# A fused decoder trunk: an eighth of the gathered v rows moved from TensorE to ScalarE and GpSimd, and the gate rows built at their use

## The chip, the cores and the metric

The kernel runs on one core of a Trainium2 chip. The metric is the device time of one execution in microseconds (us), smaller is better. A core has five engines that run their own instruction streams in order and meet through semaphores: TensorE (PE, matmuls; PEld is its weight loads), VectorE (DVE), ScalarE (ACT), GpSimd (POOL) and SyncE (SP, which issues transfers). GpSimd issues the gathers here. SBUF is the on-chip memory of 128 partitions, PSUM the accumulator memory of 8 banks of 128 x 512 float32.

## The reference, cut to what matters

There are two layers over 256 tokens of width 1024, everything in float32. Each layer adds two gated sums to the residual stream x: a token mixing (two attentions and one recurrent head group), and a retrieval layer in which every token picks 128 of 16384 single-neuron experts. The gates g_m and g_f are vectors of 1024 columns, the same for all tokens.

```
mix = jnp.concatenate([y_a, y_b, y_c], axis=-1) @ w_out[l]
x = x + g_m[:, None] * mix
...
act  = jnp.einsum('thkd,td->thk', u, hc)          # u = u_tab[eidx]
coef = gate * jax.nn.gelu(act, approximate=False)
vsel = jnp.take(v_tab, eidx, axis=0)
peer = jnp.einsum('thk,thkd->td', coef, vsel)     # 128 rows of 1024 for each token
x = x + g_f[:, None] * peer
```

## The kernel before, in words

**Tiles and phases.** Tokens stand on the 128 partitions, so there are two token tiles, and four phases of the retrieval (2 layers x 2 tiles). A phase has 128 row steps. Row step k gathers, for each of the 128 tokens, its k-th expert as 2048 numbers (1024 of u, then 1024 of v), which is 1 MB, into one of nine slots of `ringmem`. `POOL` issues these gathers in order of k, and gather k waits until the slot of row k - 9 is free.

**A row.** VectorE multiplies the u half with the token's h (held in PSUM) and sums it into `dots` (L1418). Two rows are a pair, n. ScalarE applies gelu (L1015), VectorE multiplies by the softmax gate to get `coef` (L1431), and ScalarE writes one 128 x 128 diagonal matrix of each row's coefficients (L1023, function `diagonals`). TensorE multiplies each diagonal with the row's v half and accumulates in the PSUM banks 0 and 1 (`acc`, L760, function `weigh`). A row is two products 128x512, each of which the trace shows as two records. Their last one frees the slot. After 128 rows VectorE multiplies `acc` with the gate row and adds it to x (`add_sum`, L1439 and L1440).

**Mixing beside the rows.** Phase ph runs beside the token mixing of tile ph + 1, cut into 79 segments. A table of costs (`COST`, `pace()`) fixes between which pairs each segment's instructions stand, the same table for each engine. Mixing 0 has no rows beside it. It runs beside the modulation matrices (L1052, on VectorE, whose 48 transfers use the same nine slots). The last phase has almost nothing beside it. Segments 2 to 28 are the input projection, 29 to 44 attention and the blockwise triangular inverse, 45 to 50 the recurrent state and its normalisation, 51 to 55 the output product, 57 to 74 the queries and scores.

**Gate rows.** A gate is stored as a column for every 128 of its values. To have it as a row on all partitions, ScalarE writes four diagonals (L783, `gate_diag`), TensorE multiplies a matrix of ones with them into a PSUM bank (L736, `gate_row`), and ScalarE copies 512 columns to `grow` in SBUF (L789, `gate_copy`). This is done once for each half. For g_m it stands in segments 46 to 48, with the diagonals in `hT` and bank 4 for the result. For g_f it stands in segments 75 to 77, with the diagonals in `hm` and bank 6. The second half's product can only start when the first half's copy has left the bank.

Of the kernel before, what the change touches and what calls it, by code (L numbers as in the profile page):

```python
# [6 lines left out]
ALU = mybir.AluOpType  # L7
# [91 lines left out]
def pace():  # L99

    total, done, out = sum(COST), 0, [-1] * TICKS
    for n, w in enumerate(COST):
# [15 lines left out]
       "y_out": 1, "y_sb": 1, "o_var": 1, "o_sd": 1, "y_var": 1, "y_sd": 1, "mix_ready": 1, "g_diag": 4, "g_out": 4, "g_sb": 4, "wo_out": 4, "wo_taken": 2, "x_mixed": 1,  # L118
# [19 lines left out]
def trunk(nc, x, c, final_norm_g, ada_pairs, w_groups, w_pieces, param_cols, param_rows, lora_w, subkeys_t, peer_uv,  # L138
# [4 lines left out]
    with ExitStack() as ctx:  # L143
# [15 lines left out]
        for n in ("const_in", "pcol_in", "c_in", "x_in", "c_ready", "mod_ready", "w_in0", "w_in1", "we0", "we1", "we2",  # L159
                  "lora_in", "small_in", "ln_in", "sk_in", "gain_in", "stored", "dve_step", "score_used", "idx_ready",  # L160
                  "gate_max", "gate_exp", "dots_done", "gelu_out", "coef_ready", "diag_ready", "hrep_out", "sums_taken",
                  "x_done", "fss", "fsd", "final", "eps_set"):
# [21 lines left out]
        grow = sb("grow", [P, D])  # L184
# [80 lines left out]
        gdiag = (hT[:, 0:4, :], hm[:, 0:512].rearrange("p (a c) -> p a c", a=4))  # L265
# [12 lines left out]

        def st_at(i, n):

            return 3 * (i // NT) + 2 * (i % NT) + n

        def g_at(i, n):

            return n if i == 0 else 2 + 4 * (i - 1) + n
# [8 lines left out]
        with nc.Block() as block:  # L294
# [60 lines left out]
            def _(pool):  # L355
# [5 lines left out]
                rows = peer_uv.rearrange("a e d -> (a e) d")  # L361
                for k in range(PHASES * SEL):
                    if k % TOPK == 0:
                        pool.wait_ge(s["idx_ready"], k // TOPK + 1)
# [5 lines left out]
                                                 ).then_inc(row_landed[q % RING], 16)  # L370

            @block.tensor
            def _(pe):
                def mixing(i):
# [34 lines left out]
                    def lora_in():  # L409
                        pe.wait_ge(s["lora_in"], 16 * (i + 1))  # L410
                        pe.wait_ge(s["thsg"], at("thsg", i, 1))
                        if i:
                            pe.wait_ge(s["g_sb"], g_at(i, 0))
                            pe.wait_ge(s["q_sb"], at("q_sb", i, 0))
                        for b in range(2):
# [241 lines left out]
                    for seg in range(2, SEGMENTS):  # L657
# [39 lines left out]
                        elif seg == 46:  # L697
                            state_next(0)
                            gate_row(g_at(i, 0), gdiag[0], bank[4], ("u_sb", at("u_sb", i, 1)))
                        elif seg == 47:  # L700
                            state_sum(1)
                            gate_row(g_at(i, 1), gdiag[0], bank[4], ("g_sb", g_at(i, 1)))
# [4 lines left out]
                        elif seg == 50:  # L707
                            pe.wait_ge(s["mix_ready"], at("mix_ready", i, 1))
                            pe.wait_ge(s["o_taken"], at("o_taken", i, NU))
                            turn(1, (("g_sb", g_at(i, 2)), ("sa_sb", at("sa_sb", i, 2))))  # L710
                        elif 51 <= seg <= 54:
# [3 lines left out]
                            out_product(seg - 51)  # L715
                        elif seg == 56:
# [9 lines left out]
                        if i and seg == 75:  # L726
                            gate_row(g_at(i, 2), gdiag[1], bank[6], ("q_sb", at("q_sb", i, 7)))
                        elif i and seg == 76:
                            gate_row(g_at(i, 3), gdiag[1], bank[6], ("g_sb", g_at(i, 3)))
# [825 lines left out]
```

## Time and profile before

| What | us |
|---|---|
| Median of 3 runs (lowest, highest) | 1921.21 (1920.2, 1927.48) |
| The profiled execution, its own time | 1921.61 |
| Span of its trace | 1919.8 |
| TensorE matmul busy | 1627.2 |
| VectorE busy | 1429.6 |
| ScalarE busy | 656.2 |
| GpSimd busy | 514.3 |

The busy times are of one execution and overlap each other. The share of the 16 DMA engines that is busy stands in the profile as a fraction, where about 1.01 is what a stretch shows that has no gap in it.

### The profile page before, as it was taken

The page shows a single profiled execution, that of the slowest core. Times are in us where ns is not written, and L with a number is a line of the kernel's source. Part 1 is how long each engine was busy: PE and PEld are TensorE (multiplying, and loading weights), DVE is VectorE, ACT ScalarE, POOL GpSimd, SP SyncE. Part 2 cuts the span into 40 slices and gives each one's busy share as a digit, 9 for nine tenths or more (in the row PEclk, how much of TensorE's full clock was granted, in tenths as well). Part 3 has the DMA queues.
Part 4 walks back from the last instruction along what each step waited for, and adds up shares of the span by engine and source line. Part 5 has one row for each costly group of instructions (what it writes and reads, how often), then busy time and mean ns, then how long its engine had stood idle before and what let it go on. Part 6 is the DMA issues. An engine that isn't in the chain of part 4 may idle for free.

```text
span 1919.8 us, 20976 instructions
## 1 busy us (share of the span) xinstructions
PE 1627.2 (85%) x6868; PEld 1017.1 (53%) x6868; DVE 1429.6 (74%) x3407; ACT 656.2 (34%) x1591; POOL 514.3 (27%) x564
## 2 busy tenths in 40 slices
PE   0768686998999997998999998998999998887786
PEld 0757674564556664564665664654565663333332
DVE  5768578866998666867997757868987758777754
ACT  1222123433543333433642334334642333222222
POOL 2000003222232332232232232222223333433331
PEclk9888688999999999999999999999999998999999
DMA  9963688998799999999799999998799999999995
GB/s 392 407 275 115 235 326 329 405 406 333 257 364 383 421 422 399 408 414 353 274 392 390 420 421 401 401 418 296 268 375 407 420 421 418 421 421 421 420 419 245
DMA packets 96989, 706.08 MB, mean 368 GB/s; under 512 B 10992, under 2 KB 11504, under 8 KB 13296
## 3 DMA queue, kind: packets, MB, share of 16 engines
q0 software_dynamic: 80640, 587.24, 76.6%
q1 hardware_dynamic: 16240, 117.50, 15.1%
q8 instruction: 55, 0.90, 0.2%
q14 instruction: 54, 0.44, 0.1%
HBM read 703.64 MB, written 1.05 MB: 367 GB/s over the span
## 4 chain that ended last, share of the span: by engine, by line
PE 44%; DVE 30%; DMA 18%; issue 5%; ACT 3%; POOL 0%; DVEq 0%; ACTq 0%; POOLq 0%
PE psum L760 24%; DMA ringmem<-in_peer_uv_dram,eidx 13%; DVE ringmem L1418 7%; PE psum L401 6%; PE psum L636 4%; DMA W<-in_w_groups_dram 3%; PE psum L623 3%; DMA ringmem<-in_ada_pairs_dram 2%; PE psum L404 2%; DVE ringmem L1052 2%; DVE W L1182 1%; PE psum L736 1%; ACT diag L1023 1%; DVE attn L1192 1%; DVE ast L1193 1%
## 5 line engine op out<-in xcount | busy, mean ns | idle before, releaser
L760 PE MATMUL psum<-ringmem,diag 128*128 128x512 f32 x2048 | 974.4, 623 | 124.8 <-ACT diag L1023 124.5
L368 POOL DMA_INDIRECT ringmem<-in_peer_uv_dram,eidx x512 | 488.6, 954 | 1132.3 <-PE psum L760 1086.5
L1418 DVE SCALAR_TENSOR_TENSOR ringmem<-ringmem,psum 128x1024 f32<-128x1024 f32 x512 | 613.2, 1220 | 176.6 <-DMA ringmem<-in_peer_uv_dram,eidx 162.9
L760 PEld LDWEIGHTS psum<-ringmem,diag 128*128 128x128 f32 x2048 | 391.2, 199 | 594.0 <-issue 413.0
L1023 ACT ACTIVATE diag<-K,coef 128x128 f32<-128x128 f32 x512 | 176.3, 392 | 255.3 <-DVE coef L1431 255.2
L401 PE MATMUL psum<-hT,W 128*128 128x128 f32 x1344 | 170.0, 284 | 44.3 <-DVE hT L1144 20.4
L401 PEld LDWEIGHTS psum<-hT,W 128*128 128x128 f32 x1344 | 166.8, 200 | 68.7 <-issue 41.4
L1015 ACT ACTIVATE coef<-dots 128x2 f32<-128x2 f32 x256 | 51.8, 202 | 369.6 <-DVE ringmem L1418 365.0
L1052 DVE SCALAR_TENSOR_TENSOR ringmem<-ringmem,diag 128x1024 f32<-128x1024 f32 x96 | 115.8, 1224 | 23.2 <-DMA pcols<-in_param_cols_dram 13.4
L636 PEld LDWEIGHTS psum<-hT,W 128*128 128x128 f32 x1024 | 123.3, 197 | 11.7 <-issue 7.7
L636 PE MATMUL psum<-hT,W 128*128 128x128 f32 x1024 | 126.1, 281 | 2.3 <-ACT hT L809 2.3
L1431 DVE SCALAR_TENSOR_TENSOR coef<-coef,ginv,gexp 128x2 f32<-128x2 f32 x256 | 56.7, 221 | 74.8 <-ACT coef L1015 68.5
L1015 ACT ACT_TABLE_LOAD x80 | 102.6, 1283 | 1.4
L359 POOL DMA_DIRECT2D ringmem<-in_ada_pairs_dram x48 | 25.5, 537 | 242.5 <-DVE ringmem L1052 241.7
L854 ACT ACTIVATE attn<-attn,ast 128x128 f32<-128x128 f32 (+1 forms) x64 | 28.7, 449 | 122.9 <-DVE ast L1194 122.9
L623 PE MATMUL psum<-W,hT 128*128 128x256 f32 x256 | 60.6, 394 | 2.0 <-issue 2.0
L623 PEld LDWEIGHTS psum<-W,hT 128*128 128x128 f32 x256 | 50.4, 198 | 15.9 <-issue 9.1
L383 PE MATMUL psum<-K,hm 128*128 128x128 f32 x96 | 15.4, 313 | 39.1 <-ACT hm L804 27.6
L985 ACT ACTIVATE ar<-psum 128x256 f32<-128x256 f32 x32 | 12.3, 383 | 103.9 <-PE psum L636 97.4
L404 PE MATMUL psum<-W,hT 128*128 128x260 f32 (+1 forms) x128 | 40.9, 465 | 6.0 <-DMA W<-in_w_groups_dram 6.0
L1165 DVE TENSOR_TENSOR W<-psum,K 128x512 f32<-128x512 f32 x24 | 16.6, 691 | 37.2 <-PE psum L471 36.7
L1418 DVE DVE_READ_ACCUMULATOR ringmem<-ringmem,psum 128x1 f32 x512 | 42.3, 83 | 0.0
(245 smaller groups left out, 1652.1 us busy)
## 6 DMA issues: line engine op xcount, KB each, us to landing
ringmem<-in_ada_pairs_dram POOLq DMA_DIRECT2D x48, 1024.0 KB
W<-in_w_pieces_dram SPq DMA_DIRECT2D x48, 1024.0 KB
W<-in_w_groups_dram SPq DMA_DIRECT2D x24, 1536.0 KB
W<-in_w_groups_dram SPq DMA_DIRECT2D x12, 1024.0 KB
ringmem<-in_peer_uv_dram,eidx POOLq DMA_INDIRECT x512
W<-in_w_groups_dram SPq DMA_DIRECT2D x4, 1040.0 KB
attn<-in_subkeys_t_dram SPq DMA_DIRECT2D x4, 1024.0 KB
K<-in_consts_dram SPq DMA_DIRECT2D x1, 1546.0 KB, 19.1
```

The costliest lines, as they stand in the source:

```text
L368: nc.gpsimd.indirect_dma_start(slot(k), None, rows, bass.IndirectOffsetOnAxis(ap=eidx[:, ph % 2, m:m + 1], axis=0)).then_inc(row_landed[q ...
L401: mm = nc.tensor.matmul(group_bank(g)[:, j * P:(j + 1) * P], wt[:, k, j * P:(j + 1) * P], hT[:, k, :], start=(k == 0), stop=(k == KD - 1))
L404: mm = nc.tensor.matmul(group_bank(g)[:, 0:w], hT[:, k, :], wt[:, k, 0:w], start=(k == 0), stop=(k == KD - 1))
L623: mm = nc.tensor.matmul(bank[6 + j // 2][:, (j % 2) * 256:(j % 2 + 1) * 256], hT[:, k, :], wpiece[j % 3][:, k, :], start=(k == 0), stop=(k ...
L636: mm = nc.tensor.matmul(bank[6 + h % 2][:, a * P:(a + 1) * P], wpiece[j % 3][:, k, a * P:(a + 1) * P], hT[:, k, :], start=(k == 0), stop=( ...
L760: mm = nc.tensor.matmul(acc[:, q], diag[:, k % DIAGS, :], slot(k)[:, D:][:, q], start=(k % SEL == 0), stop=(k % SEL == SEL - 1), skip_grou ...
L854: ins = nc.scalar.activation(sc[:, n % 2, a, 0:nk], sc[:, n % 2, a, 0:nk], exp, bias=ast[:, n % 2, a:a + 1], scale=DIFF_SCALE if kind == " ...
L1015: nc.scalar.activation(coef[:, q], dots[:, q], gelu).then_inc(s["gelu_out"], 1)
L1023: ins = nc.scalar.activation(diag[:, k % DIAGS, :], ident, ACT.Copy, scale=coef[:, j:j + 1])
L1052: ins = v.scalar_tensor_tensor(out=u, in0=u, scalar=1.0, in1=crow, op0=ALU.mult, op1=ALU.mult, accum_out=MC[:, l, SECTIONS[r // KD], r % K ...
L1418: ins = v.scalar_tensor_tensor(out=u, in0=u, scalar=1.0, in1=hrep, op0=ALU.mult, op1=ALU.mult, accum_out=dots[:, j:j + 1])
L1431: step(v.scalar_tensor_tensor(out=coef[:, q], in0=coef[:, q], scalar=ginv[:, ph % 2, h:h + 1], in1=gexp[:, ph % 2, m * BATCH:(m + 1) * BAT ...
```

## The change

**The v rows.** Row k with k mod 8 = 5 no longer goes through TensorE. ScalarE multiplies its v half with the coefficient, in place in the slot, instead of writing a diagonal. GpSimd adds the slot to a new SBUF sum `accv` and then frees the slot. The first such row of a phase (k mod 128 = 5) is written to `accv` by ScalarE itself, so there are 64 such rows, 4 of them without an add. GpSimd does the add of row k just ahead of gather k + 9, which needs its slot. `add_sum` adds `acc` and `accv` first.

**The gate rows.** `grow` and its copies are gone. ScalarE writes all eight diagonals of a gate to the part of `tm` that is free by then, TensorE builds the whole row in two banks, and VectorE reads it there. For g_m that is after the second quarter of the output product, in banks 4 and 5. VectorE copies each half to `hm` ahead of the multiplication, since the other operand is in PSUM too. For g_f it is at the end of the queries, in banks 6 and 7, where the row stays until `add_sum`.

```diff
-       ... "g_diag": 4, "g_out": 4, "g_sb": 4, ...
+       ... "g_diag": 2, "g_out": 2, ...
-        grow = sb("grow", [P, D])
+        accv = sb("accv", [P, D])
-        gdiag = (hT[:, 0:4, :], hm[:, 0:512].rearrange("p (a c) -> p a c", a=4))
+        gdiag = tm[:].rearrange("p g k c -> p (g k) c")[:, 0:KD, :]
+        def on_gpsimd(k):
+            return k % 8 == 5
...
+                def weigh(k):
+                    pool.wait_ge(s["v_weighed"], k // 8 - k // SEL)
+                    nc.gpsimd.tensor_tensor(accv[:], accv[:], slot(k)[:, D:], ALU.add).then_inc(freed(k)[0], 1)
+                    pool.wait_ge(*freed(k))
+
                 for k in range(PHASES * SEL):
+                    if k >= RING and on_gpsimd(k - RING) and (k - RING) % SEL != 5:
+                        weigh(k - RING)
...
@@ TensorE
-                            gate_row(g_at(i, 0), gdiag[0], bank[4], ("u_sb", at("u_sb", i, 1)))
...
-                            gate_row(g_at(i, 1), gdiag[0], bank[4], ("g_sb", g_at(i, 1)))
...
                             out_product(seg - 51)
+                            if seg == 52:
+                                gate_row(g_at(i, 0), 4)
...
-                def gate_row(nth, src, dst, bank_free):
+                def gate_row(nth, b):
                     pe.wait_ge(s["g_diag"], nth + 1)
-                    pe.wait_ge(s[bank_free[0]], bank_free[1])
-                    for j in range(4):
-                        mm = nc.tensor.matmul(dst[:, j * P:(j + 1) * P], ones[:], src[:, j, :], start=True, stop=True)
+                    for k in range(KD):
+                        mm = nc.tensor.matmul(bank[b + k // 4][:, k % 4 * P:(k % 4 + 1) * P], ones[:], gdiag[:, k, :],
+                                              start=True, stop=True)
...
                     for k in range(n * BATCH, (n + 1) * BATCH):
+                        if on_gpsimd(k):
+                            continue
...
@@ ScalarE, diagonals(n)
+                        if on_gpsimd(k):
+                            if k % SEL == 5:
+                                if k >= SEL:
+                                    act.wait_ge(s["sums_taken"], k // SEL)
+                                w = nc.scalar.activation(accv[:], slot(k)[:, D:], ACT.Copy, scale=coef[:, j:j + 1])
+                                w.then_inc(freed(k)[0], 1)
+                            else:
+                                nc.scalar.activation(slot(k)[:, D:], slot(k)[:, D:], ACT.Copy, scale=coef[:, j:j + 1]
+                                                     ).then_inc(s["v_weighed"], 1)
+                            continue
                         ins = nc.scalar.activation(diag[:, k % DIAGS, :], ident, ACT.Copy, scale=coef[:, j:j + 1])
...
@@ VectorE, add_mix(half) and add_sum(ph)
-                        dve.wait_ge(s["g_sb"], g_at(i, half + 1))
-                        step(v.tensor_tensor(hm[:, q], bank[6 + half][:, :], grow[:, q], ALU.mult), "wo_taken")
+                        dve.wait_ge(s["g_out"], g_at(i, 1))
+                        step(v.tensor_copy(hm[:, q], bank[4 + half][:, :]))
+                        step(v.tensor_tensor(hm[:, q], bank[6 + half][:, :], hm[:, q], ALU.mult), "wo_taken")
...
-                    step(v.tensor_tensor(hm[:], acc, grow[:], ALU.mult), "sums_taken")
+                    dve.wait_ge(*freed((ph + 1) * SEL - 3))
+                    step(v.tensor_tensor(hm[:], acc, accv[:], ALU.add), "sums_taken")
+                    dve.wait_ge(s["g_out"], g_at(ph + 1, 2) if ph + 1 < PHASES else g_at(PHASES, 1))
+                    step(v.tensor_tensor(hm[:], psum[:, 6 * 512:8 * 512], hm[:], ALU.mult))
```

TensorE's rows before, in phase 0 around the state update of mixing 1 (L585 to L597 the state, L736 the gate products, L760 row products of a pair, L607 to L614 the recurrent output):

```order
L595 MATMUL psum<-tm 128x128
L597 MATMUL psum<-AL,tm 128x128
L736 MATMUL psum<-hT,ones 128x128 x4
L585 MATMUL psum<-ST,T 128x128 x3
L736 MATMUL psum<-hT,ones 128x128 x4
L760 MATMUL psum<-ringmem,diag 128x512 x4
L607 MATMUL psum<-ST,lora 128x128 x2
```

And the same engine now, first that place (from the state update to the recurrent output), and then, behind the "...", the output product (L640) where the gate row (L751) now stands. The row products are L777:

```order
L612 MATMUL psum<-tm 128x128
L614 MATMUL psum<-AL,tm 128x128
L602 MATMUL psum<-ST,T 128x128 x3
L777 MATMUL psum<-ringmem,diag 128x512 x2
L624 MATMUL psum<-ST,lora 128x128 x2
...
L777 MATMUL psum<-ringmem,diag 128x512 x2
L640 MATMUL psum<-W,hT 128x256 x8
L751 MATMUL psum<-tm,ones 128x128 x8
L777 MATMUL psum<-ringmem,diag 128x512 x4
L640 MATMUL psum<-W,hT 128x256 x8
```

The two gate products left the stretch between state and recurrent output and stand as one group of eight between quarters two and three of the output product; a pair that holds a row of GpSimd has two products 128x512 in place of four.

ScalarE's rows before, at the same place of phase 0 (L783 gate diagonals, L789 gate copies, L1023 row diagonals, L1015 gelu):

```order
L783 ACTIVATE hT<-K,MC 128x128 x4
L789 ACTIVATE grow<-psum 128x512
L783 ACTIVATE hT<-K,MC 128x128 x4
L1023 ACTIVATE diag<-K,coef 128x128 x2
L1015 ACTIVATE coef<-dots 128x2
L779 ACT_TABLE_LOAD
L779 ACTIVATE gexp,gsum<-gexp 128x16
L789 ACTIVATE grow<-psum 128x512
```

ScalarE's rows now, from just ahead of that place to the eviction of the turned output (L971). L1044 are row diagonals, L1041 is the weighing of a v half in its slot, L1024 gelu, L961 the root of the variance, L800 the gate diagonals:

```order
L1044 ACTIVATE diag<-K,coef 128x128
L1041 ACTIVATE ringmem<-ringmem,coef 128x1024
L1024 ACTIVATE coef<-dots 128x2
...
L961 ACTIVATE small<-small,stat 128x6
L1044 ACTIVATE diag<-K,coef 128x128 x2
L1024 ACT_TABLE_LOAD
L1024 ACTIVATE coef<-dots 128x2
L800 ACTIVATE tm<-K,MC 128x128 x4
L1044 ACTIVATE diag<-K,coef 128x128 x2
L1024 ACTIVATE coef<-dots 128x2
L971 ACTIVATE hT<-psum 128x512
L800 ACTIVATE tm<-K,MC 128x128 x4
```

ScalarE no longer has a gate copy that waits for TensorE between its row instructions, and every fourth pair has one diagonal and one 128x1024 multiplication in place of two diagonals.

## Rows read from the trace of the kernel before

**Rows 1.** Stretches of the span: busy time of each engine, TensorE clock, DMA share

```profile
core 0: us, PE busy (x) PEld busy (x) DVE busy (x) ACT busy (x) POOL busy (x), PEclk, DMA share, GB/s
0.00:304.00 304.00, 193.12 (x1180) 172.90 (x1180) 211.99 (x459) 62.83 (x150) 36.67 (x59) 0.85 0.74 288
304.00:450.00 146.00, 126.36 (x572) 81.38 (x572) 106.50 (x266) 55.28 (x124) 39.15 (x40) 0.92 0.98 394
450.00:575.00 125.00, 114.66 (x484) 68.01 (x484) 115.62 (x279) 62.49 (x142) 35.92 (x38) 0.99 0.84 312
575.00:755.00 180.00, 163.47 (x700) 103.57 (x701) 120.05 (x292) 60.43 (x154) 50.81 (x54) 0.96 1.00 411
755.00:890.00 135.00, 127.09 (x582) 81.05 (x581) 101.84 (x249) 50.59 (x116) 37.87 (x40) 0.97 0.98 392
890.00:1000.00 110.00, 100.94 (x435) 61.60 (x434) 101.31 (x265) 57.70 (x134) 32.20 (x34) 0.97 0.89 334
...
1178.00:1310.00 132.00, 123.61 (x567) 79.42 (x567) 98.33 (x240) 48.93 (x113) 35.94 (x38) 0.97 0.97 389
1310.00:1420.00 110.00, 103.09 (x447) 62.61 (x446) 103.15 (x252) 59.22 (x130) 30.02 (x32) 0.97 0.84 307
...
1590.00:1895.00 305.00, 240.20 (x495) 97.73 (x496) 220.94 (x519) 76.08 (x217) 111.97 (x119) 0.93 1.01 420
1895.00:1920.00 25.00, 12.65 (x35) 5.52 (x33) 9.48 (x15) 7.41 (x19) 0.00 (x0) 0.88 0.19 80
```

**Rows 2.** VectorE's waits in 480 to 570 us

```profile
DVE T L1375 <- PE psum L572: 0.4, 1, 0.4
DVE coef L1431 <- ACT coef L1015: 0.3, 1, 0.3
```

**Rows 3.** Groups by line, whole span: busy us, mean ns, idle before

```profile
L760 PE MATMUL psum<-ringmem,diag 128*128 128x512 f32 x2048 | 974.4, 623 | 124.8 <-ACT diag L1023 124.5
L1023 ACT ACTIVATE diag<-K,coef 128x128 f32<-128x128 f32 x512 | 176.3, 392 | 255.3 <-DVE coef L1431 255.2
L368 POOL DMA_INDIRECT ringmem<-in_peer_uv_dram,eidx x512 | 488.6, 954 | 1132.3 <-PE psum L760 1086.5 <-DVE ringmem L1052 25.5 <-issue 20.3
L1310 DVE RECIPROCAL T<-T 128x384 f32<-128x384 f32 x4 | 10.2, 2553 | 0.1
L804 ACT ACTIVATE hm<-xs,stat 128x1024 f32<-128x1024 f32 x8 | 9.1, 1142 | 9.8 <-DVE stat L1076 9.8
L789 ACT ACTIVATE grow<-psum 128x512 f32<-128x512 f32 x16 | 9.5, 592 | 44.6 <-PE psum L736 44.6
```

**Rows 4.** The chain around the gate row of mixing 1 (start us, us, what)

```profile
577.13 2.02 PE psum L736 x8
...
579.66 1.27 ACT hT L783 x4
...
580.98 2.04 PE psum L736 x8
583.03 3.43 PE psum L760 x8
```

**Rows 5.** VectorE's waits in 570 to 600 us

```profile
DVE hm L1235 <- PE psum L614: 3.9, 1, 3.9
```

**Rows 6.** The chain at the end of the kernel

```profile
1878.48 15.11 DMA ringmem<-in_peer_uv_dram,eidx
...
1896.77 1.17 PE psum L736 x8
...
1899.20 10.58 PE psum L760 x24
...
1911.12 1.24 DVE xs L1440
```

**Rows 7.** VectorE groups with two SBUF operands, 450 to 575 us

```profile
L1431 DVE SCALAR_TENSOR_TENSOR coef<-coef,ginv,gexp 128x2 f32<-128x2 f32 x18 | 4.0, 222 | 0.9 <-ACT coef L1015 0.3
L1211 DVE SCALAR_TENSOR_TENSOR attn<-attn,ast 128x256 f32<-128x256 f32 x6 | 2.9, 485 | 0.2
```

More of the change, by code:

```diff
@@ L283, in g_at @@
         def g_at(i, n):
-            return n if i == 0 else 2 + 4 * (i - 1) + n
+            return n if i == 0 else 1 + 2 * (i - 1) + n
         def group_bank(g):
@@ L370, in _ @@
                                                  ).then_inc(row_landed[q % RING], 16)
+                for k in range(PHASES * SEL - RING, PHASES * SEL):
+                    if on_gpsimd(k):
+                        weigh(k)
             @block.tensor
@@ L725, in mixing @@
                             query(*divmod(seg - QRY0, 2))
[L726 to L729, printed above, removed]
-                def gate_row(nth, src, dst, bank_free):
+                        if i and seg == 77:
+                            pe.wait_ge(s["q_sb"], at("q_sb", i, PH))
+                            gate_row(g_at(i, 1), 6)
+                def gate_row(nth, b):
                     pe.wait_ge(s["g_diag"], nth + 1)
-                    pe.wait_ge(s[bank_free[0]], bank_free[1])
-                    for j in range(4):
-                        mm = nc.tensor.matmul(dst[:, j * P:(j + 1) * P], ones[:], src[:, j, :], start=True, stop=True)
+                    for k in range(KD):
+                        mm = nc.tensor.matmul(bank[b + k // 4][:, k % 4 * P:(k % 4 + 1) * P], ones[:], gdiag[:, k, :],
+                                              start=True, stop=True)
                     mm.then_inc(s["g_out"], 1)
                 def last_gate():
-                    for n in range(2):
-                        yield 75 + n
-                        gate_row(g_at(PHASES, n), gdiag[1], bank[6],
-                                 ("g_sb", g_at(PHASES, n)) if n else ("q_sb", at("q_sb", PHASES, 0)))
+                    yield 77
+                    pe.wait_ge(s["x_done"], PHASES - 1)
+                    gate_row(g_at(PHASES, 0), 6)
                 def place_h(ph):
@@ L779, in gate_exp, with gate_diag @@
                     nc.scalar.activation(e, e, exp, accum_out=gsum[:, i % 2, h:h + 1]).then_inc(s["gate_exp"], 1)
-                def gate_diag(l, section, half, dst):
-                    for j in range(4):
-                        ins = nc.scalar.activation(dst[:, j, :], ident, ACT.Copy,
-                                                   scale=MC[:, l, section, 4 * half + j:4 * half + j + 1])
-                    ins.then_inc(s["g_diag"], 1)
-                def gate_copy(nth, half, src):
-                    act.wait_ge(s["g_out"], nth + 1)
-                    nc.scalar.activation(grow[:, half * 512:(half + 1) * 512], src, ACT.Copy).then_inc(s["g_sb"], 1)
+                def gate_diag(l, section, half):
+                    for k in range(4 * half, 4 * half + 4):
+                        ins = nc.scalar.activation(gdiag[:, k, :], ident, ACT.Copy, scale=MC[:, l, section, k:k + 1])
+                    if half:
+                        ins.then_inc(s["g_diag"], 1)
                 def mixing(i):
```

48 lines of the change are left out of this document (23 added, 25 removed).

## The prediction

> **What bounds the kernel now.** I read the stretches first [rows 1], since the whole-span shares (TensorE 85%, VectorE 74%) mix stages with different limits. A stretch whose transfers have no gap shows a DMA share of 1.01, so 1.01 less the share, times the length, is the time in which the transfers were not the limit. No stretch can win more than that unless it moves fewer bytes, and the change moves the same bytes. After the first 304 us there are four kinds of stretch:
>
> - A, projection (304 to 450, 755 to 890, 1178 to 1310): TensorE busy 87 to 94%, DMA share 0.97 to 0.98. Missing are 146 x 0.03 + 135 x 0.03 + 132 x 0.04 = 13.8 us.
> - B, attention (450 to 575, 890 to 1000, 1310 to 1420): DMA share 0.84, 0.89, 0.84. Missing are 125 x 0.17 + 110 x 0.12 + 110 x 0.17 = 53 us. TensorE is at 92 to 94% here too, but VectorE is at 92 to 94% as well, and its own waits tell who leads: in the 90 us from 480 it waited 0.7 us in all for another engine [rows 2]. The few per cent that are left are the steps between instructions. B is VectorE's.
> - D, output product and queries (575 to 755, then the same at 1000 to 1178 and 1420 to 1590): share 1.00, so 0.01 x 528 = 5.3 us missing.
> - E, the last phase (1590 to 1895): share 1.01 for 305 us, nothing missing.
>
> The first 304 us hold no rows and the last 25 us have few transfers. I take them apart by their chains.
>
> **TensorE loses 64 rows.** A pair is 3.43 us [rows 4], a row 1.72, so 64 rows are 110 us of matmul work; that is the size the change aims at. Where does it count?
> - E: nothing. The transfers set the pace there, TensorE is idle for a fifth of it.
> - D: below the 5.3 us, taken together with the gate rows.
> - B: nothing, because VectorE leads and its rows stay.
> - A: GpSimd issued 40 + 40 + 38 = 118 gathers in it [rows 1], so some 15 rows leave, 25 us of TensorE. But the transfers can only give back 13.8 us. What is missing there comes partly from TensorE being full, partly from dependent steps at the stage's ends. Between 0 and 13.8 I take half: -7 us.
>
> **ScalarE.** A diagonal is 0.39 us; scaling 128x1024 is 1.14 us as L804 does it [rows 3]. 60 + 4 rows cost 64 x 0.75 = 48 us more, and 16 copies of 0.59 go (9.5 us). ScalarE is busy for half of B and less elsewhere, and the pair's remaining diagonal is signalled ahead of the long multiplication, so TensorE gets it no later. Cost 0. Without that cover it would be 0.75 us for each such row, and gelu of the next pair is what queues behind it.
>
> **GpSimd.** 60 adds of 128x1024 with two SBUF inputs. No row shows this engine computing. From below, VectorE does such an add in 1.24 us (L1440) [rows 6]; from above, the dearest elementwise operation of the trace is the reciprocal, 2.55 us for 384 columns, or 6.8 us for 1024 [rows 3]. I take 2.5 us, twice VectorE's, since it is the same kind of add and the engine is not VectorE. The GPSIMD Engine Reference of the Trainium skill, section 3.1 (elementwise, side by side), has 4497 ns for such an add of 2048 columns, so an estimate of 2.25 us; the sum would come out the same.
> Queued behind an add is gather k + 9 and those after it. Before, that gather starts when TensorE frees the slot, 1.72 us after the slot of row k - 1. Now it starts after that gather's issue (0.95) and the add (2.5), so some 1.7 us later, once in eight rows. A gather takes 15.1 us from issue to landing in E [rows 6] while one row's transfer takes about 305 / 119 = 2.6 us, so six stand in the queue and a delay of 1.7 us (even 6.0) is hidden. Eight gathers and an add are 7.6 + 2.5 us in the 20 us that eight rows take. Cost 0.
> VectorE beside an add: in B every 0.1 us of VectorE is 0.1 us of the kernel. GpSimd issued 38 + 34 + 32 gathers there, so 13 adds fall into B. Nothing in this trace shows the two engines in each other's way, L1211 takes 485 ns whatever GpSimd does [rows 7], but neither does GpSimd compute in it. Ends: 0, and 13 x 2.5 = 33 us if each add stops VectorE for its whole length. I take 5, nearer the end that has a row.
>
> **Gate rows.** On the chain of mixing 1 the row of g_m goes product, copy, diagonals, product: from 577.13 to 583.03, 5.9 us in which TensorE has little else to do than wait for ScalarE's second diagonals; eight such records take 2.02 us here and 1.17 at the end of the kernel [rows 4, 6]. All of it leaves this place. At the new place stand 16 records, 2.3 us at the shorter of the two durations, and a copy of 128x512 on VectorE, 0.6 us by half of L1440, ahead of each of the two multiplications.
> - Mixing 0, where no transfer covers this part (share 0.74 in the mean): 5.9 - 2.3 - 0.6, so -3 us.
> - Mixings 1 to 3, in D: VectorE waited 3.9 us for the output behind it [rows 5], but D has only 5.3 us to give in all three. With the rows' relief I take -4 us.
> - Rows of g_f: in stretches that the transfers fill, 0.
>
> **The end.** ScalarE's gate copies held up a pair of diagonals; from 1899.20 TensorE works off six rows in 10.58 us [rows 6]. Now one row of the six (k = 509) is an add beside them, and the hold-up is gone. That is worth up to 1.7 us, but the last pair can't be multiplied before it has landed, and I take 0.4. Against it stands one more VectorE operation of 1.24 us in `add_sum`. Net +1 us. The other three `add_sum` are hidden by transfers.
>
> **Sum.** -7 (A) + 5 (B) - 4 (D) - 3 (mixing 0) + 1 (end) = -8 us on the 1921.6 us of the profiled execution, whose span is 1919.8 and which is 0.4 us above the median of the three runs: 1913.5 us. Ends of this case: -14 + 0 - 5 - 3 to -3 + 8 - 2, or about 1900 to 1922. What a measurement of this kernel can tell from no change is about 0.5%, 9.6 us, so the forecast lies within it, close to its edge at 1911.6.
>
> **Rivals.**
> 1. TensorE does lead in A and nothing stands in VectorE's way. For it: TensorE at 87 to 94% in A, and L760 as the largest group of all with 974.4 us [rows 3]. Against it: the DMA share. Then A gives its 14 to 25 us, D its 5, mixing 0 its 3, the end takes 1: 21 to 32 us less, 1890 to 1900.
> 2. VectorE is stopped by each add (the other side). The place is B. Of VectorE's operations with two SBUF inputs, L1431 and L1211 alone start 24 times in the 125 us [rows 7]; with the 16 of smaller groups of the same view that is 0.32 each us, so an add of 2.5 us meets one in half of the cases and then holds it for 1.5 us, 0.8 us in the mean, 13 x 0.8 = 10 us: that gives 1918 to 1919, no change. If each add stops it fully, 33 us: 1921.6 - 13 + 33 = 1941. It decides from 13 x 1.8 us on: with 1.8 us lost by each add in B the kernel is 0.5% slower. SBUF — State Buffer of the Trainium skill, section "Who interferes with whom", has a VectorE operation with two SBUF inputs blocked until a GpSimd one that reads SBUF has ended; by that rule it is the 10 us. The row operation L1418 has its second input in PSUM and would pass. The trace of before cannot show it.
> 3. The relief does nothing, the transfers and VectorE hold all of it: -3 (mixing 0) + 1 + 5: 1924, no change.
>
> **Chances.** Forecast 0.42, of which half lies below 1911.6; rival 1 0.20; rival 2 in its mild form 0.13, in its full form 0.15; rival 3 0.10. Faster by over 0.5%: 0.21 + 0.20 = 0.41. Slower: 0.15 and 0.02 from mishaps of the others, 0.17. Within: 0.42. The range from 1894 to 1936 leaves out the outer half of rival 1 and of rival 2's full form.
>
> **What the profile after would show.** In A a TensorE busy share that falls by some 8 points with the DMA share rising towards 1.01; if the stretch is as long as before, the transfers held it. In B VectorE still above 90% with waits near zero; L1211, L1123 or L1431 with a longest duration far above 485, 700 and 222 ns would be rival 2. GpSimd's add by its own row. The gate products once, of 16 records, behind the second quarter of the output product, and no copy to `grow`. In E the same 2.6 us for each row. It would be wrong if the adds took over 6 us, or if B shortened: then VectorE was not its bound.

## The result, and the profile after

| | median (lowest to highest), us |
|---|---|
| Before, 20 runs | 1920.44 (1915.35 to 1928.06) |
| Changed, 20 runs | 1928.53 (1923.34 to 1933.85) |
| Ratio | 1.0042, 95% interval 1.003 to 1.0054 |

The kernel is 8 us slower where 8 us less was forecast. The profiled execution has a span of 1928.1 us, 8.3 more than before. Row k starts at the same place of the program in both kernels, so the start of VectorE's row operation k cuts the span into stages that can be compared. A is rows 0 to 48, 128 to 176 and 256 to 304; B is 48 to 80, 176 to 208 and 304 to 336; D is 80 to 128, 208 to 256 and 336 to 392; E is 392 to 511; the end is all from row 511. I worked this table out from those starts in the profiled execution of each kernel (us):

```
kernel                row 0   A      B      D      E      end
before                307.4  498.5  322.6  474.1  300.9  16.3
changed               312.4  489.1  337.2  471.9  300.1  17.5
e1_gates_only         316.7  496.5  322.1  475.2  300.2  17.5
e3_tiny               312.6  477.7  325.4  469.6  301.3  17.5
e4_write_only         318.2  484.6  330.1  468.6  301.8  17.5
e5_timed              317.3  480.2  329.2  469.6  301.5  19.2
e6_filler             309.3  493.7  333.6  471.0  300.0  17.5
e7_timed_filler       309.5  481.1  327.4  470.0  301.5  19.2
e8_timed_filler_end   308.7  482.5  327.3  469.3  301.4  19.2
e9_adds_alone         312.7  497.7  328.2  478.8  299.8  17.5
```

Changed less before: +5.0 up to row 0, -9.4 in A, +14.6 in B, -2.2 in D, -0.8 in E, +1.2 at the end, in sum +8.3 with rounding.

Each line of the table is one execution, so it is coarser than the medians. The profiled execution of e3_tiny (1905.97 us) lies 5.2 us below that kernel's median, and its span is 23.9 us below the changed kernel's where the medians differ by 17.4. e6_filler and the changed kernel have the same program from row 0 on, and differ by 4.6 us in A and 3.6 us in B.

The same stages in stretches, first the three of A in the kernel before (these bounds differ from those of [rows 1]; the columns are the same):

```profile
307.00:473.00 166.00, 146.34 (x638) 91.27 (x639) 123.36 (x300) 63.63 (x143) 44.56 (x47) 0.94 0.96 384
735.00:901.00 166.00, 148.90 (x641) 91.60 (x639) 124.90 (x304) 63.48 (x145) 44.43 (x47) 0.95 0.98 393
1159.00:1326.00 167.00, 149.62 (x643) 92.34 (x642) 125.30 (x300) 63.57 (x143) 44.37 (x47) 0.95 0.97 388
```

Then the changed kernel: the three of A, and the first of B, D, and E.

```profile
312.00:470.00 158.00, 135.87 (x613) 85.98 (x613) 127.04 (x299) 68.13 (x143) 55.32 (x51) 0.93 0.99 405
737.00:904.00 167.00, 140.36 (x621) 87.57 (x622) 133.50 (x307) 68.87 (x147) 58.80 (x55) 0.95 0.98 393
1163.00:1327.00 164.00, 142.47 (x620) 88.39 (x618) 130.94 (x299) 67.99 (x142) 56.32 (x53) 0.93 0.98 398
470.00:585.00 115.00, 100.95 (x429) 63.25 (x430) 103.85 (x248) 57.46 (x122) 36.47 (x34) 0.92 0.82 306
585.00:737.00 152.00, 137.26 (x614) 88.17 (x612) 109.74 (x253) 54.44 (x133) 63.28 (x56) 0.95 1.00 410
1510.00:1810.00 300.00, 234.66 (x697) 114.20 (x696) 237.20 (x555) 92.32 (x227) 139.62 (x127) 0.91 1.01 418
```

TensorE did lose its work: in A from 444.9 to 418.7 us, 26.2 us for the 18 rows that leave there. But VectorE, whose row work in A is the same, is busy for 391.5 us where it was 373.6. The page shows it for the whole span:

```profile
PE 1558.1 (81%) x6612; PEld 981.5 (51%) x6612; DVE 1496.5 (78%) x3419; ACT 696.4 (36%) x1575; POOL 660.3 (34%) x624
```

VectorE has 67 us more than before. Its new operations (a copy of 128x512 twice in each mixing, 0.70 us, and one 128x1024 more in each of four `add_sum`, 1.22 us) are 10.5 us of that. The groups by line tell where the rest is; they answer to [rows 3] and [rows 7]:

```profile
L777 PE MATMUL psum<-ringmem,diag 128*128 128x512 f32 x1792 | 898.2, 647 | 171.3 <-ACT diag L1044 171.2
L1041 ACT ACTIVATE ringmem<-ringmem,coef 128x1024 f32<-128x1024 f32 x60 | 68.0, 1134 | 0.0
L370 POOL TENSOR_TENSOR accv<-accv,ringmem 128x1024 f32<-128x1024 f32 x60 | 141.5, 2358 | 10.9 <-ACT ringmem L1041 9.6
L1453 DVE SCALAR_TENSOR_TENSOR coef<-coef,ginv,gexp 128x2 f32<-128x2 f32 x256 | 82.8, 324 | 47.3 <-ACT coef L1024 40.9 <-DVE ast L1215 0.3 <-DVE prow L1374 0.2
L1130 DVE CAST topf<-topi 128x32 f32<-128x32 uint32 x32 | 17.7, 553 | 0.2
L1230 DVE TENSOR_TENSOR ast<-ast,small 128x1 f32<-128x1 f32 x24 | 13.7, 571 | 0.8
L1440 DVE SCALAR_TENSOR_TENSOR ringmem<-ringmem,psum 128x1024 f32<-128x1024 f32 x512 | 613.0, 1220 | 165.5 <-DMA ringmem<-in_peer_uv_dram,eidx 156.6 <-PE psum L765 1.2 <-DVE coef L1453 0.2
```

GpSimd's add takes 2.36 us and ScalarE's weighing 1.13 us, near the forecast. The `coef` product was 222 ns [rows 7] and is 324 ns in the mean; the cast was 203 ns and is 553; the one-column product (L1230) was 159 ns and is 571. The row operation, whose second input is in PSUM, keeps its 1220 ns. TensorE waits 171 us for diagonals where it was 125 [rows 3]. The timeline of one `coef` beside one add (start, duration, engine, line) shows the form of it:

```profile
1586.39 2.60 DVE L1453 SCALAR_TENSOR_TENSOR coef<-coef,ginv,gexp 128x2 f32<-128x2 f32 x1 [0.27 <-ACT coef L1024]
1586.62 2.35 POOL L370 TENSOR_TENSOR accv<-accv,ringmem 128x1024 f32<-128x1024 f32 x1
1589.03 1.22 DVE L1440 SCALAR_TENSOR_TENSOR ringmem<-ringmem,psum 128x1024 f32<-128x1024 f32 x1
1589.03 0.69 ACT L1044 ACTIVATE diag<-K,coef 128x128 f32<-128x128 f32 x2 [2.67 <-DVE coef L1453]
1589.78 6.32 PE L777 MATMUL psum<-ringmem,diag 128*128 128x512 f32 x8 [2.50 <-ACT diag L1044]
```

A 0.22 us operation ends with the add, at 1588.99, and diagonals, TensorE and the next row stand behind it. VectorE and TensorE both lose. 33 of the 60 adds made a VectorE operation longer by over 0.05 us, by 59 us together; 13 of the 14 `coef` products that ran beside an add are among them.

Mixing 0 next. Its chain before (start, us, what), from VectorE's first state operation to the first operation of `add_mix`:

```profile
201.47 0.56 DVE AL L1258
...
210.92 0.45 PE psum L607 x4
...
216.53 0.57 DVE AL L1263
...
245.80 0.70 DVE hm L1272
```

And after, where L1279, L624, L1284 and L1293 are the same places:

```profile
200.55 0.56 DVE AL L1279
...
208.28 1.22 PE psum L624 x4
...
219.19 0.57 DVE AL L1284
...
241.07 1.78 PE psum L751 x16
...
249.86 0.70 DVE hm L1293
```

TensorE's timeline in between, first of before and then of after, where L585 and L602 are the state sum:

```profile
204.93 2.07 PE L736 MATMUL psum<-hT,ones 128*128 128x128 f32 x8
206.90 1.65 PE L585 MATMUL psum<-ST,T 128*128 128x128 f32 x6
208.85 2.07 PE L736 MATMUL psum<-hT,ones 128*128 128x128 f32 x8 [0.29 <-ACT hT L783]
210.71 0.66 PE L607 MATMUL psum<-ST,lora 128*128 128x128 f32 x4
```

```profile
205.98 1.65 PE L602 MATMUL psum<-ST,T 128*128 128x128 f32 x6 [1.91 <-DVE ST L1286]
208.28 1.22 PE L624 MATMUL psum<-ST,lora 128*128 128x128 f32 x4 [0.65 <-DVE AL L1279]
```

Recurrent output and next state (210.92 to 216.44 before, 208.28 to 219.10 after) take 10.8 us in place of 5.5: the first four records 1.22 us in place of 0.66 (the chain counts 0.45 of these, as they overlap the gate products). The stretch of 205 to 220 us, first of before and then of after, says why in its clock column:

```profile
205.00:220.00 15.00, 11.13 (x70) 10.38 (x70) 7.96 (x15) 2.35 (x6) 0.53 (x1) 0.73 0.64 232
205.00:220.00 15.00, 12.45 (x54) 11.74 (x54) 4.69 (x9) 0.00 (x0) 0.53 (x1) 0.50 0.52 187
```

0.50 of full speed is the lower level, 1.2 GHz. Before, the gate products and the state sum kept TensorE working from 204.93 to 210.92 but for 0.29 us, and the recurrent output ran at the higher level. Now TensorE stands still for 1.91 us while VectorE does its three steps, and for 0.65 us behind the state sum, and its clock stays at the lower level until after 219 us.

### The profile page after: what moved, and what is told of

Its sections match the earlier page's. It is cut to its first block, busy times and chain, and to the rows that moved or that the text cites. A ratio compares the mean times of both kernels' runs of the same rounds, so it can differ in the third digit from the quotient of the medians.

```text
span 1928.1 us, 20577 instructions
## 1 busy us (share of the span) xinstructions
PE 1558.1 (81%) x6612; PEld 981.5 (51%) x6612; DVE 1496.5 (78%) x3419; ACT 696.4 (36%) x1575; POOL 660.3 (34%) x624
## 3 DMA queue, kind: packets, MB, share of 16 engines
q1 hardware_dynamic: 16240, 117.50, 15.1%
## 4 chain that ended last, share of the span: by engine, by line
PE 39%; DVE 32%; DMA 19%; issue 5%; ACT 3%; POOL 1%; DVEq 0%; ACTq 0%; POOLq 0%
PE psum L777 19%; DMA ringmem<-in_peer_uv_dram,eidx 15%; DVE ringmem L1440 7%; PE psum L417 5%; PE psum L653 5%; PE psum L640 3%; DMA W<-in_w_groups_dram 2%; DMA ringmem<-in_ada_pairs_dram 2%; DVE ringmem L1073 2%; PE psum L420 2%; DVE coef L1453 1%; DVE W L1203 1%; DVE attn L1213 1%; DVE ast L1214 1%; DVE W L1202 1%
## 5 line engine op out<-in xcount | busy, mean ns | idle before, releaser
L777 PE MATMUL psum<-ringmem,diag 128*128 128x512 f32 x1792 | 898.2, 647 | 171.3 <-ACT diag L1044 171.2
L1440 DVE SCALAR_TENSOR_TENSOR ringmem<-ringmem,psum 128x1024 f32<-128x1024 f32 x512 | 613.0, 1220 | 165.5 <-DMA ringmem<-in_peer_uv_dram,eidx 156.6
L777 PEld LDWEIGHTS psum<-ringmem,diag 128*128 128x128 f32 x1792 | 352.4, 206 | 604.4 <-issue 364.4
L1044 ACT ACTIVATE diag<-K,coef 128x128 f32<-128x128 f32 x448 | 157.7, 393 | 317.6 <-DVE coef L1453 317.6
L1024 ACT ACTIVATE coef<-dots 128x2 f32<-128x2 f32 x256 | 51.8, 202 | 362.5 <-DVE ringmem L1440 361.7
L370 POOL TENSOR_TENSOR accv<-accv,ringmem 128x1024 f32<-128x1024 f32 x60 | 141.5, 2358 | 10.9 <-ACT ringmem L1041 9.6
L1453 DVE SCALAR_TENSOR_TENSOR coef<-coef,ginv,gexp 128x2 f32<-128x2 f32 x256 | 82.8, 324 | 47.3 <-ACT coef L1024 40.9
L1041 ACT ACTIVATE ringmem<-ringmem,coef 128x1024 f32<-128x1024 f32 x60 | 68.0, 1134 | 0.0
L640 PE MATMUL psum<-W,hT 128*128 128x256 f32 x256 | 60.4, 392 | 2.0 <-issue 2.0
L640 PEld LDWEIGHTS psum<-W,hT 128*128 128x128 f32 x256 | 50.1, 197 | 15.8 <-issue 9.1
```

The lines of the kernel that those rows point to most:

```text
L370: nc.gpsimd.tensor_tensor(accv[:], accv[:], slot(k)[:, D:], ALU.add).then_inc(freed(k)[0], 1)
L640: mm = nc.tensor.matmul(bank[6 + j // 2][:, (j % 2) * 256:(j % 2 + 1) * 256], hT[:, k, :], wpiece[j % 3][:, k, :], start=(k == 0), stop=(k ...
L777: mm = nc.tensor.matmul(acc[:, q], diag[:, k % DIAGS, :], slot(k)[:, D:][:, q], start=(k % SEL == 0), stop=(k % SEL == SEL - 1), skip_grou ...
L1024: nc.scalar.activation(coef[:, q], dots[:, q], gelu).then_inc(s["gelu_out"], 1)
L1044: ins = nc.scalar.activation(diag[:, k % DIAGS, :], ident, ACT.Copy, scale=coef[:, j:j + 1])
L1440: ins = v.scalar_tensor_tensor(out=u, in0=u, scalar=1.0, in1=hrep, op0=ALU.mult, op1=ALU.mult, accum_out=dots[:, j:j + 1])
```

## The experiments

"Before" was timed again on the chip of each group: 1920.41 us for the first four, 1922.57 us for the other four. The ratios are to these, and experiments of different groups are compared by them.

**e1_gates_only.** All rows on TensorE, the gate rows as changed; `add_sum` copies `acc` in place of adding `accv`.

```diff
-            return k % 8 == 5
+            return False
-                    dve.wait_ge(*freed((ph + 1) * SEL - 3))
-                    step(v.tensor_tensor(hm[:], acc, accv[:], ALU.add), "sums_taken")
+                    step(v.tensor_copy(hm[:], acc), "sums_taken")
```

> The changed kernel with no row moved: all rows stay on TensorE, only the gate rows are built at their new place, and add_sum copies the PSUM sum where the changed kernel adds the GpSimd sum to it. The output is the reference's. Theory (the gate products before kept TensorE's clock up ahead of the recurrent output of mixing 0): mixing 0 ends some 5 us later than before, as in the changed kernel (row 0 of the retrieval at 312 us against 307 us), the granted clock of 205 to 220 us is 0.5, and the whole is 4 to 7 us slower than before. Rival (the 5 us come from something that the moved rows do to the program): row 0 starts at 307 us, and the whole is within 2 us of before.

Measured: 1930.12 us, ratio 1.0044 (1.0025 to 1.0063). The gate part alone is as slow as the whole change, and slower than the 4 to 7 us that I expected. 205 to 220 us has clock 0.50 again; B is unchanged (322.1). Its row 0 is 4 us later than in the changed kernel, and this comes from ahead of any edit: in 80 to 100 us the clock was 0.74 here and 0.93 there. Whether that belongs to this kernel or to the one execution profiled, one trace can't tell.

**e3_tiny.** GpSimd clears one column of `accv` in place of the add, with the same waits and signals. It leaves the 60 added rows out of the sum.

```diff
-                    nc.gpsimd.tensor_tensor(accv[:], accv[:], slot(k)[:, D:], ALU.add).then_inc(freed(k)[0], 1)
+                    nc.gpsimd.memset(accv[:, 0:1], 0.0).then_inc(freed(k)[0], 1)
```

> The changed kernel with each GpSimd add replaced by a memset of one column of accv; it leaves the contribution of 60 of the 512 rows out. ScalarE's weighing and the order of the gathers stay. Theory (GpSimd's reading add blocks VectorE): VectorE's busy time falls by 55 to 60 us, its coefficient operation is back at 222 ns in the mean, the attention stretches get 14 to 18 us shorter together, and the whole is 16 to 20 us faster than the changed kernel, some 10 us faster than the kernel before. Rival (the cost is the weighing on ScalarE in front of the diagonals, or the late gathers): VectorE's durations fall, but the whole stays within 3 us of the changed kernel.

Measured: 1911.14 us, ratio 0.9953 (0.9939 to 0.9967). All waits and moves are there and only the add's length is gone, and the kernel is 17 us faster than the changed one (1928.53). VectorE's busy time is 1439.9 us, 57 less. B is 11.8 us shorter than in the changed kernel, where I expected 14 to 18. `coef` is back at its old duration:

```profile
L1453 DVE SCALAR_TENSOR_TENSOR coef<-coef,ginv,gexp 128x2 f32<-128x2 f32 x256 | 56.9, 222 | 50.4 <-ACT coef L1024 44.1 <-DVE ast L1215 0.3 <-DVE prow L1374 0.2
```

A is 20.8 us shorter than before, and its stretches show the transfers at or near their limit of 1.01:

```profile
313.00:469.00 156.00, 135.81 (x613) 85.95 (x614) 122.51 (x298) 68.29 (x143) 44.30 (x51) 0.94 1.00 408
732.00:895.00 163.00, 141.57 (x623) 88.45 (x622) 126.98 (x306) 68.23 (x145) 46.60 (x54) 0.94 0.99 400
1151.00:1310.00 159.00, 139.84 (x623) 87.17 (x621) 126.31 (x300) 67.99 (x144) 45.92 (x53) 0.96 0.99 410
```

**e4_write_only.** GpSimd clears the whole slot (128x2048) in place of the add: it is busy for long, but reads nothing. It leaves out the same 60 rows.

```diff
+WRITE = 2048
...
-                    nc.gpsimd.tensor_tensor(accv[:], accv[:], slot(k)[:, D:], ALU.add).then_inc(freed(k)[0], 1)
+                    nc.gpsimd.memset(slot(k)[:, 0:WRITE], 0.0).then_inc(freed(k)[0], 1)
```

> The changed kernel with each GpSimd add replaced by a memset of the whole slot, 2048 columns, which writes and does not read and should keep GpSimd for 1 to 3 us; it leaves the contribution of 60 of the 512 rows out. Theory (what blocks VectorE is the reading of SBUF by the add): no VectorE operation is longer than before, and the time is within 2 us of the one with the one-column memset. Rival 1 (any GpSimd operation on SBUF blocks VectorE for its length): VectorE's busy time stays up by 20 to 60 us and the time is near the changed kernel's. Rival 2 (the delay of the gather behind GpSimd's work is what costs): VectorE's durations fall but the time stays near the changed kernel's.

Measured: 1921.45 us, ratio 1.0006 (0.9991 to 1.002). Groups of its trace (L1454 is `coef`, L1232 the one-input scaling of the attention weights):

```profile
L371 POOL MEMSET ringmem<- 128x2048 f32 x60 | 109.1, 1819 | 12.5 <-ACT ringmem L1042 12.5
L1454 DVE SCALAR_TENSOR_TENSOR coef<-coef,ginv,gexp 128x2 f32<-128x2 f32 x256 | 56.8, 222 | 48.5 <-ACT coef L1025 42.2 <-DVE ast L1216 0.3 <-DVE prow L1375 0.2
L1131 DVE CAST topf<-topi 128x32 f32<-128x32 uint32 x32 | 9.1, 283 | 0.2
L1232 DVE TENSOR_SCALAR attn<-attn,ast 128x256 f32<-128x256 f32 x12 | 7.9, 660 | 0.4
```

An instruction of 1.82 us that only writes leaves the two-input `coef` alone: seven of them ran beside a memset and each took 0.22 us. So it is GpSimd's reading that stops it. But the memset does stop others: the scaling has 660 ns for the 353 of e3_tiny, the cast 283 for 192. So there are two kinds of stop. Casts are longer beside the add too, so it meets both kinds. My expectation, no operation longer and a time within 2 us of e3_tiny, missed: it is 10 us more. VectorE is busy for 14 us more than there, and up to 5.6 us can be the start of row 0 (318.2 for 312.6), ahead of which the two programs are the same.

**e5_timed.** The add waits for the `coef` of the next pair, so that it starts beside a row operation, whose second input is in PSUM.

```diff
                     pool.wait_ge(s["v_weighed"], k // 8 - k // SEL)
+                    pool.wait_ge(s["coef_ready"], k // 2 + 2)
```

> The changed kernel with one more wait in front of each add: until VectorE has written the coefficients of the next pair. VectorE's next two operations are then the two row operations, 2.6 us, which take their second input from PSUM, so the add of 2.36 us should lie beside these. The output is the reference's. Theory (only operations with two SBUF inputs, or the small casts and scalar operations, are blocked): VectorE's busy time falls by 50 us or more against the changed kernel, and the time by 12 to 18 us, to 4 to 9 us below the kernel before. Rival (the gathers behind the add now start 3 to 5 us later and the transfers lose what VectorE wins): DMA share in the last phase below 1.00 and a gain of under 5 us. Rival (the row operations are blocked as well): L1440 gets longer by 1 us or more beside each add and nothing is won.

Measured: 1916.81 us, ratio 0.9984 (0.9972 to 0.9996), 12 us below the changed kernel with the same work. That is the lower edge of the 12 to 18 us that I expected. The timeline of one add:

```profile
504.78 0.22 DVE L1454 SCALAR_TENSOR_TENSOR coef<-coef,ginv,gexp 128x2 f32<-128x2 f32 x1
505.03 1.22 DVE L1441 SCALAR_TENSOR_TENSOR ringmem<-ringmem,psum 128x1024 f32<-128x1024 f32 x1
505.15 2.36 POOL L371 TENSOR_TENSOR accv<-accv,ringmem 128x1024 f32<-128x1024 f32 x1 [2.93 <-DVE coef L1454]
506.18 1.22 DVE L1441 SCALAR_TENSOR_TENSOR ringmem<-ringmem,psum 128x1024 f32<-128x1024 f32 x1
```

The add lies inside two row operations and neither is longer. VectorE's busy time is 1453.9 us, 43 less, where I expected 50 or more; `coef` has 231 ns. What is left is mostly casts (10 of them, 9 us). The gather behind the add starts later, and that cost nothing in D and E: 469.6 and 301.5 as in e3_tiny (469.6 and 301.3). Its end is 1.7 us longer (19.2 us for 17.5).

**e6_filler.** In mixing 0 alone TensorE does four unused products of 128x128 after each half of the state update, where the gate products were.

```diff
+FILL = 4
...
                         elif seg == 46:
                             state_next(0)
+                            keep_busy(i)
                         elif seg == 47:
                             state_sum(1)
+                            keep_busy(i)
...
+                def keep_busy(i):
+                    if i == 0:
+                        pe.wait_ge(s["u_sb"], 1)
+                        for _ in range(FILL):
+                            nc.tensor.matmul(bank[4][:, 0:P], ones[:], ident, start=True, stop=True)
```

> The changed kernel with four matmuls 128x128 of ones and the identity, whose result is not used, behind the state product and again behind the next one, in mixing 0 only; this is where the gate products of g_m stood before. The output is the reference's. Theory (the gate products kept TensorE's clock from staying low, and their removal made the recurrent output behind them take twice as long): the granted clock of 205 to 220 us is back at 0.7 or more, the 48 weight and product records of the output run at the shorter duration, and the kernel is 3 to 5 us faster than the changed kernel. Rival (the clock is a chance of that run, or the filler costs what it wins): clock still 0.5, time within 2 us of the changed kernel.

Measured: 1927.12 us, ratio 1.0024 (1.0013 to 1.0035) where the changed kernel has 1.0042, which is 3.5 us less; row 0 comes 3.1 us earlier. The same 15 us:

```profile
205.00:220.00 15.00, 10.97 (x74) 10.29 (x73) 8.38 (x16) 0.00 (x0) 0.53 (x1) 0.84 0.67 250
```

The work that computes nothing brings the clock from 0.50 to 0.84. From the operation L1279 to L1284 of the changed kernel it is 18.6 us there, 15.1 before, and 13.8 here (202.29 to 216.08 us). So the stretch gave back 4.9 us. Row 0 gains less, since L1279 itself starts 1.7 us later than in the changed kernel, ahead of the edit.

**e7_timed_filler** and **e8_timed_filler_end.** The two edits together; in e8 the last add of the kernel (row 509) doesn't wait. The diff is e8's, of the waits alone.

```diff
+                    if k < PHASES * SEL - RING:
+                        pool.wait_ge(s["coef_ready"], k // 2 + 2)
```

> The changed kernel with both the wait for the next pair's coefficients in front of each GpSimd add, and the filler matmuls of mixing 0. The output is the reference's. If the two costs are apart from each other their gains add: 1916.8 less 3 to 5 us, 1912 to 1914 us, 6 to 9 us below the kernel before. If not, it is no faster than the one with the wait alone.

> As the one with the wait and the filler, but the last add of the kernel does not wait for the coefficients of the last pair. The wait made the stretch from the last row operation to the end 19.2 us against 17.5 in the changed kernel, so 1.7 us should come back: 1910 to 1912 us, about 0.5% below the kernel before. The output is the reference's.

Measured: e7 1908.34 us, ratio 0.9925 (0.9911 to 0.9938), the fastest kernel of the study and below the 1912 to 1914 that I expected. Against e5_timed the ratio is 11 us lower, for 3 to 5 expected; the traces have 8.3 us, 7.8 of them ahead of row 0. e8 1909.02 us, 0.9927 (0.9912 to 0.9942): the same. Its end stayed at 19.2 us, where I expected the 1.7 us back, so the wait of the last add isn't what makes e5's end longer. TensorE's clock does. This is the stretch from 2 to 8 us behind the start of row 511, with TensorE's last eight row records in it, first in the changed kernel and then in e8:

```profile
1912.65:1918.65 6.00, 3.70 (x8) 1.44 (x8) 1.67 (x2) 0.45 (x2) 0.00 (x0) 1.00 0.00 0
1891.16:1897.16 6.00, 5.40 (x8) 2.03 (x8) 0.01 (x1) 0.45 (x2) 0.00 (x0) 0.72 0.00 0
```

The same eight records take 5.40 us for 3.70, with a granted clock of 0.72 for 1.00, and e5_timed has the same two numbers. Why the clock falls there in the timed kernels is not shown.

**e9_adds_alone.** e1_gates_only with 59 adds of the same size whose result nobody uses (the trace has 59, the changed kernel 60), ahead of gather k after its slot is free.

```diff
+                adds = 1
+                nc.gpsimd.memset(accv[:], 0.0).then_inc(s["v_weighed"], 1)
+                pool.wait_ge(s["v_weighed"], 1)
...
                     pool.wait_ge(slot_free[q % RING], q // RING)
+                    if k >= RING and (k - RING) % 8 == 5 and (k - RING) % SEL != 5:
+                        adds += 1
+                        nc.gpsimd.tensor_tensor(accv[:], accv[:], slot(k)[:, D:], ALU.add).then_inc(s["v_weighed"], 1)
+                        pool.wait_ge(s["v_weighed"], adds)
```

> The kernel with the gate rows alone (all 512 rows on TensorE) plus the 60 GpSimd adds at the places where the changed kernel has them; each adds the v half of a slot that TensorE has freed to accv, and the sum is not used. The output is the reference's. It has the cost of the adds without the relief of TensorE. Theory (each add blocks VectorE for up to its length, which counts in the attention stretches and, where TensorE waits for VectorE, in the projection too): VectorE's busy time rises by 50 to 60 us, the attention stretches by 12 to 15 us, the whole by 12 to 25 us over the kernel with the gate rows alone, to 1942 to 1955 us. Rival (the adds cost only where TensorE has been relieved, since elsewhere TensorE covers VectorE's stall): attention stretches up, whole up by under 8 us.

Measured: 1938.07 us, ratio 1.0086 (1.0072 to 1.01), 8 us over e1_gates_only by the ratios. That lies between the 12 to 25 us of my theory and the rival's under 8, at the rival's edge. B is 6.1 us longer, where I expected 12 to 15, D 3.6, A 1.2. VectorE is held by fewer operations here (L1452 is `coef`):

```profile
L1452 DVE SCALAR_TENSOR_TENSOR coef<-coef,ginv,gexp 128x2 f32<-128x2 f32 x256 | 64.1, 250 | 84.7 <-ACT coef L1023 78.4 <-DVE ast L1214 0.3 <-DVE prow L1373 0.2
```

VectorE's busy time is 27.7 us over e1_gates_only's, not the 50 to 60 expected. In A, where TensorE still has all its rows and is full, it is 7.8 us more, and A is only 1.2 us longer. In the changed kernel VectorE is busy for 15.5 us more in A than in e3_tiny, and A is 11.4 us longer (489.1 less 477.7). So the adds take back part of the very gain that they are made for.

"Rows only", with the old gate rows, was not run, so what the moved rows do without the gate part is known only as a difference of the runs above.

## Why the prediction was wrong, step by step

It missed the direction. The sum said -8, the span shows +8.3. By ratios the parts are: gate rows +0.44%, relief of TensorE (e1_gates_only to e3_tiny) -0.91%, adds (e3_tiny to changed) +0.89%. The first two may hold up to 0.2% each of the shift ahead of row 0 (316.7 us in e1_gates_only, 312.6 in e3_tiny). The range's upper end was also added up wrongly: -3 + 8 - 2 gives 1924.6, not 1922.

- **A, forecast -7, measured -9.4: near, but by two misses that cancel.** "Half of what is missing" was wrong: with the adds cut to nothing A gives 20.8 us in its one execution, and with the adds timed 17 to 18 (e5_timed, e7_timed_filler). The ceiling was wrong too. The bounds 304 to 450, 755 to 890 and 1178 to 1310 cut 23, 31 and 35 us off the three parts of A, and part of those edges (450 to 473, 890 to 901 and 1310 to 1326 us, with DMA shares of 0.90, 0.93 and 0.91) is where the transfers had gaps. With the row starts as bounds the DMA shares are 0.96, 0.98 and 0.97, so 8.3 + 5.0 + 6.7 = 20.0 us were missing, and 18 rows leave, not 15. In e3_tiny as much came back. TensorE's busy share of A fell from 89 to 86% in the changed kernel, not by the 8 points named. Against the gain the adds cost 11.4 us (a difference of single executions, and two with the same rows differ by 4.6 us), for which A had no term: I priced a held VectorE only where it leads, though the diagonals wait for its `coef` everywhere, and TensorE was no longer full.
- **B, forecast +5, measured +14.6: the mis-sized term.** The adds are 337.2 - 325.4 = 11.8 us of it, and 2.8 us come without them. Only 9 adds start within B, not the 13 counted, so each cost 1.3 us where 5 / 13 = 0.4 was taken; 9.3 of the 11.8 us are VectorE's longer busy time. I took the end "that has a row", but no row of before has GpSimd computing, so that row said nothing of a conflict. Rival 2 in its mild form had 13 x 0.8 = 10 us for B and was right in kind; its size came out by too many adds at too low a price, and it, too, had no term outside B. SBUF — State Buffer of the Trainium skill, section "Who interferes with whom", has a VectorE operation with two SBUF inputs held by a GpSimd one that reads SBUF, not by one that only writes: the trace agrees (324 ns beside adds, 222 beside the memset, 1220 for the row operation, as before). The same section names casts and scalings among the operations that can enter a mode in which they contend with GpSimd, without a condition on what GpSimd reads; the trace agrees for the cast (553 ns beside adds and 283 beside the memset, for 192). Casts and scalings were not in the estimate.
- **Mixing 0, forecast 5.9 - 2.3 - 0.6, so -3, measured +5.0: the step that failed in kind.** Up to L1279 the changed kernel was 0.9 us ahead. The 5.9 us did not come off: 201.47 to 210.92 before is 9.45 us, 200.55 to 208.28 after is 7.73, so 1.7. The gate products had covered VectorE's three steps and the state sum (L602), which now lie on the chain. Then the clock: +5.3 us. From L1284 to the copy 30.7 us for 29.3, +1.4, where the gate row at its new place has 1.78 us of the chain, and from there to row 0 +0.9. Together -0.9 - 1.7 + 5.3 + 1.4 + 0.9 = +5.0. I had the price of eight records at both speeds [rows 4, 6] and did not ask what the products did for those behind them.
- **D, forecast -4, measured -2.2.** e3_tiny has -4.5. The difference goes with the adds, but e6_filler, with the same rows as the changed kernel, has -3.1, so it is hardly clear of what single executions differ by.
- **E 0 and the end +1**: -0.8 and +1.2. The delayed gather cost nothing there: D and E of e5_timed bear it out. The adds kept VectorE busy for 15 us more in E than in e3_tiny, and E was not longer, since the transfers set its pace. The add's 2.36 us lie between the 2.5 taken and the estimate of 2.25 from the GPSIMD Engine Reference of the Trainium skill.
- **ScalarE, forecast 0: too low.** It is part of the 2.8 us by which B is longer in e3_tiny than before. In each of the three parts of B VectorE's wait for ScalarE's gelu went from 0.3 to 0.8 or 0.9 us, and its waits for TensorE went from 7.3 to 9.1 us in all; e1_gates_only, without the moved rows, has 0.3 and 7.3. The prediction had named this queue, gelu behind the weighing, and put it at nothing since ScalarE is busy for only half of B. In the first part of B (468.96 to 580.03 us) of e3_tiny, against [rows 2]:

```profile
DVE T L1397 <- PE psum L589: 1.7, 1, 1.7
DVE coef L1453 <- ACT coef L1024: 0.9, 1, 0.9
```

Settled: that reading adds hold VectorE, by e3, e4 and e5; that the gate part is slow through the clock, by e1 and e6. Open is the exact size of the clock's part. Row 0 moved by 3.1 us between changed and e6, by 7.8 between e5 and e7, and between traces with a clock of 0.74 or of about 0.93 in 80 to 100 us it differs by 4 to 6 us without an edit there. Open is also what of the 2.8 us in B is ScalarE's weighing and what the waits for TensorE, and why B stays 4.8 to 6.6 us longer than before with the adds timed (e7_timed_filler, e5_timed).

## What to carry to other kernels

Work given to GpSimd was not free for VectorE here: look at which VectorE operations have two SBUF inputs or are casts and scalings, and start the GpSimd one beside a long operation with an input in PSUM. That ordering alone was worth 12 us here. Before taking "useless waiting" off a chain, ask what ran beside it, and what the products there did for TensorE's clock: eight unused products repaid themselves (the 7.8 us between the row 0 of e5_timed and that of e7_timed_filler hold some 4 us of the unrelated shift, 3.1 us is the more careful figure). And cut a trace at program points, not at round times, before a ceiling is worked out from it.

## What the runs showed of the hardware that was not expected

- A 128x2 product on VectorE took 2.60 us beside an add of 2.35 us, though its record starts 0.23 us ahead of the add's, longer than the 0.22 us that it needs alone. Of the 13 that were held 8 start ahead of the add's record, by up to 0.45 us.
- A GpSimd memset of 1.82 us that reads nothing lengthened VectorE casts (283 ns for 192) and scalings with one large input (660 ns for 353), but no `coef` product.
- TensorE's granted clock in the same 15 us of the program was 0.73, 0.50 and 0.84, by whether the gate products, nothing, or unused products stood between the steps. The same recurrent output and state took 5.5 us in the first case and 10.8 us in the second.
